# Moving on-chip DMAs out of the narrow block of a SwiGLU, and reordering a context load, in a two-block transformer kernel

## The chip, the cores and the metric

The kernel runs on one core of a Trainium2 chip. The metric is the device time of one execution in microseconds (us), the median of three runs.

## The reference

The kernel computes two stacked blocks on 256 tokens of width 2048, all in float32. The first is a macaron block: `h += 0.5 * swiglu(rmsnorm(h))` (called ffn1 here), then a mixer of a state-space branch and a dilated attention, then a second SwiGLU (ffn2). The second block modulates its normalised inputs by `c @ w_mod + b_mod` (of width 3 x 2048, for two condition vectors), projects a context of 256 tokens and the latent through `w_in`, and runs an mLSTM and an attention over both. The change concerns ffn1, ffn2 and what is prepared beside ffn2:

```python
def swiglu(x, w_gate, w_up, w_down):
    return (jax.nn.silu(x @ w_gate) * (x @ w_up)) @ w_down
# D_MODEL = 2048, D_FF = 5504 = 43 * 128
```

## The kernel before, in words

**Split products.** Each float32 product is made of three TensorE (PE) passes. A value is split into a rounded high part (hi) and a rest (lo), and hi x hi, hi x lo and lo x hi are added up in PSUM (lines 301 to 303, and 1030 to 1032 in the down product).

**The stream of chunks.** All weights pass through the core as one stream of 1059 chunks of 128 x 2 x 512 values (512 KB), numbered through all products. A chunk passes a ring of four slots, in four steps:

- SP issues its load (`load_chunk`), once VectorE (DVE) is done with the chunk four before it (`w_lo_done`).
- ScalarE (ACT) rounds it into `w_hi` (`round_chunk`, line 242), once it has landed and PE has used the chunk four before it (`w_used`).
- DVE forms the rest in `w_lo` (`rest_chunk`, line 249).
- PE multiplies, 12 matmuls a chunk, and counts `w_used`.

The lists of ACT and DVE run ahead of the PE's by `LEAD` = 4 chunks: their step `j` of a block handles chunk `j + 4` of that block, so the last four steps handle the first four chunks of the next block. Every engine works its list in order.

**The ffn.** The 5504 hidden columns go in 11 blocks (`NB`): ten of 512, and a last, narrow one of 384 (`LAST`). A block is a pass of 8 gate chunks and a pass of 8 up chunks. At its end DVE forms silu(gate) x up in PSUM and transposes it in squares of 32 into `gated` (`turn_gated_dve`). 16 on-chip DMAs, the "moves", put the squares in their places in `g_raw` (`move_gated_sp`, line 839). Each move has 32 KB, or 24 KB for the narrow block, in runs of 128 bytes; SP issues them behind the up loads of the next block, two behind each. ACT then rounds the block's four tiles into `g_hi` (`hi_tiles`, line 843: it waits until all 16 moves of the block have landed), and DVE forms `g_lo` (`lo_tiles`, line 847). In the block that follows, `hi_tiles` stands on ACT behind the rounding of chunk 15, and `lo_tiles` on DVE behind the rest of chunk 17, which is the second chunk of what comes next.

**The down product.** It has 4 column blocks (q = 0 to 3) of 22 chunks each. Before its first matmul PE waits for the `lo_tiles` of the first ten blocks:

```python
pe.wait_ge(g_lo_done, NB * (n_use + 1) - 1)
```

The moves of the narrow block itself go behind the down loads 8 to 15 of q = 0. Their tiles are needed from chunk 20 of q = 0 on.

**What runs beside.** GpSimd (POOL) loads tiles of `w_mod` (512 KB each) into a ring of two, and DVE multiplies them into PSUM (`mod_pair_dve`, lines 736 and 739; two operations a tile, eight tiles a pass, one pass a block). The narrow block of ffn1 has no such pass, and the one of ffn2 has one. The last pass stands in the down product of ffn2, q = 0, at steps 4, 6, ..., 18. POOL also loads the 256 context rows in two halves into `ctx_nat`, which lies over `silu_gate` and `gated`. So the first half waits until the moves of the narrow block have landed (`g_moved`), and it is queued on POOL before the last four tiles of `w_mod`. Its statistics, root and normalisation are at steps 16, 18 and 20 of q = 0 (`CX_STATS`, `CX_ROOT`, `CX_NORM`), and PE transposes it from chunk 4 of q = 1 on.

Of the kernel before, what the change touches and what calls it, by code (L numbers as in the profile page):

```python
# [63 lines left out]
LEAD = 4  # L64
# [51 lines left out]
def build(nc, A, out):  # L116
    ctx = ExitStack()
    with ctx:
# [149 lines left out]
        def split_ahead(eng, s0, k, i, nch, first=LEAD, last=None):  # L268

            for j in range(first, nch + LEAD if last is None else last):  # L270
                s = s0 + j
                c = None if i is None else i * k + s
                if eng is nc_act:
                    round_chunk(eng, s, c, None if i is None else i * (k // SLOTS) + s // SLOTS)
                else:
                    rest_chunk(eng, s, c)
# [412 lines left out]
        NB = 11  # L689
        LAST = D_FF - (NB - 1) * BLK  # L690

        MOD_PASSES = {"ffn1": 0, "ffn2": 9}
        MOD_BLOCK = tuple(range(8)) + (8,) + tuple(range(8)) + (9, 10, 11)
        N_MODS = len(MOD_BLOCK)
# [23 lines left out]
        def mod_loads_pool(pool, first, last):  # L718

            for n in range(first, last):  # L720
                if n >= 2:
                    pool.wait_ge(mod_used, 2 * n - 2)
                pool.dma_start(mod_ring[int(n >= 8 * MOD_PASSES["ffn2"])][n % 2][:].rearrange("p (k n) -> p k n", k=2),  # L723
                               cols(A["w_mod_2"], 2 * (n % 8), MOD_BLOCK[n // 8] * BLK)).then_inc(mod_ready[n % 2], 16)
# [56 lines left out]
        def first(b):  # L781
            return isinstance(b, int) and b == 0

        def width(b):
            return LAST if isinstance(b, int) and b == NB - 1 else BLK

# [6 lines left out]
        def ffn_sp(sp, name, w_gate, w_up, w_down, between=None):  # L793
            n_use = int(name == "ffn2")

            def it(b, s, c, p, i, mod):
                for m, w in enumerate((w_gate, w_up)):
                    for j in range(8):
                        if first(b) and m == 0 and between is not None:
                            between(sp, j)  # L800
                        load_chunk(sp, s + 8 * m + j, cols(w, 2 * j, b * BLK, width(b)), c + 8 * m + j)
                        if m and not first(b):
                            move_gated_sp(sp, n_use, b - 1, j)
            ffn_iterations(sp, name, it)
            s1 = AT[name][0] + 16 * NB
            wd = w_down.rearrange("(k p) n -> p k n", p=P)
            for q in range(4):
                for j in range(DOWN_CHUNKS):
                    load_chunk(sp, s1 + q * DOWN_CHUNKS + j, wd[:, 2 * j:min(2 * j + 2, FT), q * BLK:(q + 1) * BLK])
                    if q == 0 and 8 <= j < 16:  # L810
                        move_gated_sp(sp, n_use, NB - 1, j - 8)

        def tiles_of(b):
            return slice(4 * b, min(4 * b + 4, FT)) if isinstance(b, int) else bass.ds(b * 4, 4)
# [12 lines left out]
            dve.transpose(gated[:, 0:n // P, :, :].rearrange("p t h c -> p h t c"),  # L827
                          pst[:, 0:2, 0:n].rearrange("p h (t c) -> p h t c", c=P)).then_inc(g_turned, 1)

        def move_gated_sp(sp, n_use, b, j):  # L830

            if j == 0:
                sp.wait_ge(g_turned, b + (NB * n_use + 1))
            n = width(b) // P
            for pair in range(2 * j, 2 * j + 2):
                src, dst = pair // GROUPS, pair % GROUPS
                o = g_raw[32 * dst:32 * dst + 32, tiles_of(b), :].rearrange("p t (h c) -> p (t h) c", h=2)
                i = gated[32 * src:32 * src + 32, 0:n, :, :].rearrange("p t h c -> p (t h) c")
                sp.dma_start(o[:, :, 32 * src:32 * src + 32], i[:, :, 32 * dst:32 * dst + 32]).then_inc(g_moved, 16)
# [10 lines left out]
        def ffn_act(act, name, n_use):  # L850

            def it(b, s, c, p, i, mod):
                n = width(b)
                if first(b):
                    for j in range(LEAD, 8 + LEAD):
                        round_chunk(act, s + j)
                        first_step_act(act, 2 * n_use, j)
                    act.wait_ge(cn_rstd, 2 * n_use + 1)
                else:
                    split_ahead(act, s, 16, i, 16, LEAD, 8 + LEAD)  # L860
                act.wait_ge(w_used, c + 8)
                act.wait_ge(fetched[1], p + 1)
                for h in range(2):
                    ins = act.activation(silu_gate[:, h, 0:n], acc[:, 0, h, 0:n], ACT.Silu, scale=rstd[:, h:h + 1])
                ins.then_inc(fetched[0], 1)
                split_ahead(act, s, 16, i, 16, 8 + LEAD, 12 + LEAD)
                if not first(b):
                    hi_tiles(act, n_use, b - 1)
                split_ahead(act, s, 16, i, 16, 12 + LEAD, 16 + LEAD)
                if n_use == 0 and first(b):  # L870
                    act.wait_ge(c_loaded, 32)
                    act.activation(c_act[:], c_col[:].rearrange("p v k -> p k v"), ACT.Silu).then_inc(c_silu, 1)
                if n_use == 0 and isinstance(b, int) and b in (0, NB - 1):
                    ssm_params_act(act, int(b > 0))
            ffn_iterations(act, name, it)

        def ffn_dve(dve, name, n_use, loaded=None):
            b0 = NB * n_use

            def it(b, s, c, p, i, mod):  # L880
                n = width(b)
                if first(b):
                    for j in range(LEAD, 8 + LEAD):
                        rest_chunk(dve, s + j)
                        first_step_dve(dve, 2 * n_use, j, loaded)
                    split_ahead(dve, s, 16, i, 16, 8 + LEAD, 16 + LEAD)
                    if n_use == 0:
                        eye32_dve(dve)
                        dve.wait_ge(c_silu, 1)
                else:  # L890
                    for j in range(16):
                        split_ahead(dve, s, 16, i, 16, j + LEAD, j + LEAD + 1)
                        if j == 13:
                            lo_tiles(dve, n_use, b - 1)
                        if mod is not None and j % 2 == 0:
                            mod_pair_dve(dve, n_use, mod, j // 2)
                dve.wait_ge(w_used, c + 16)
                dve.wait_ge(fetched[0], p + 2)
                if not first(b):
                    dve.wait_ge(g_turned, b + b0)  # L900
                for h in range(2):
                    ins = dve.scalar_tensor_tensor(out=pst[:, h, 0:n], in0=acc[:, 1, h, 0:n], scalar=rstd[:, h:h + 1],
                                                   in1=silu_gate[:, h, 0:n], op0=ALU.mult, op1=ALU.mult)
                ins.then_inc(fetched[1], 1)
                turn_gated_dve(dve, n_use, b, p)
                if mod is not None:
                    mod_turn_dve(dve, n_use, mod)
            ffn_iterations(dve, name, it)
# [18 lines left out]
            else:  # L927
                eng.wait_ge(fetched[q // 2], p + NB + 2)

        CX_STATS = ((0, 16), (1, 22))  # L930
        CX_ROOT = ((0, 18), (1, 24))
        CX_NORM = ((0, 20), (1, 25))
        CX_TURN_AT = ((), (4, 6, 8, 10), (2, 4, 6, 8), ())

        def cx_turn_pe(pe, h, g, p0):
# [17 lines left out]
        def cx_step_act(act, q, j):  # L953
            if (q, j) in CX_ROOT:
                act.wait_ge(cn_mean, CX_ROOT.index((q, j)) + 4)
                act.activation(norm_root[:, 0:1], norm_mean[:, 0:1], ACT.Sqrt).then_inc(cn_root, 1)
# [10 lines left out]
        def cx_step_dve(dve, q, j):  # L967
            if q and j == LEAD + 1:
                dve.wait_ge(*((pst_evac, 2 + q // 2) if q % 2 == 0 else (fetched[q // 2], AT["ffn2"][1] + NB + 2)))
                rows_stats_dve(dve, q - 1)  # L970
            if (q, j) in CX_STATS:
                dve.wait_ge(cx_loaded, 16 * (CX_STATS.index((q, j)) + 1))
                for b in range(4):
# [4 lines left out]
                dve.tensor_scalar(norm_mean[:, 0:1], row_mv[:, 0, 1:2], EPS, None, ALU.add).then_inc(cn_mean, 1)  # L978
            if (q, j) in CX_NORM:
                dve.wait_ge(cn_root, CX_NORM.index((q, j)) + 4)  # L980
                steps.did(dve.reciprocal(rstd[:, 0:1], norm_root[:, 0:1]))
# [2134 lines left out]
        def _(pool):  # L3116
# [25 lines left out]
            for dst, name in B2_ROWS:  # L3142
                pool.dma_start(dst, A[name].partition_broadcast(P)).then_inc(b2_consts, 16)
            pool.wait_ge(w_used, AT["ffn2"][0])
            mod_loads_pool(pool, 8 * MOD_PASSES["ffn2"], 8 * N_MODS - 4)
            for h in range(2):
                if h:
                    pool.wait_ge(cx_turned, 4)
                else:
                    pool.wait_ge(g_moved, 2 * NB * MOVED)  # L3150
                pool.dma_start(ctx_nat[:], A["ctx_2"].rearrange("(h p) d -> p h d", p=P)[:, h, :]).then_inc(cx_loaded, 16)
                if h == 0:
                    mod_loads_pool(pool, 8 * N_MODS - 4, 8 * N_MODS)
            pool.wait_ge(cx_turned, 8)
            pool.dma_start(fin_row[:], A["final_norm"].partition_broadcast(P)).then_inc(fin_loaded, 16)
            pool.wait_ge(mod_used, 16 * N_MODS)
# [92 lines left out]
```

## Time and profile before

| | us |
|---|---|
| median of 3 runs | 3180.91 |
| lowest, highest | 3177.61, 3181.41 |
| the profiled execution | 3181.68 |
| its span in the trace | 3179.9 |
| PE busy in the span | 3147.3 (99%) |
| DVE busy | 2104.6 (66%) |
| ACT busy | 1478.6 (46%) |

The rows below come from the profiled execution, in us from the start of the span. A busy PE is not a PE at its peak, because matmuls are pipelined and overlap. In a row of a timeline, the bracket at its end is the idle time of the engine before it, and what ended that. In a row of windows, PEclk is the granted TensorE clock as a share of full speed, and the DMA share is the mean busy share of the core's 16 DMA engines.

### The profile page before, as it was taken

The page shows a single profiled execution, that of the slowest core. Times are in us where ns is not written, and L with a number is a line of the kernel's source. Part 1 is how long each engine was busy: PE and PEld are TensorE (multiplying, and loading weights), DVE is VectorE, ACT ScalarE, POOL GpSimd, SP SyncE. Part 2 cuts the span into 40 slices and gives each one's busy share as a digit, 9 for nine tenths or more (in the row PEclk, how much of TensorE's full clock was granted, in tenths as well). Part 3 has the DMA queues.
Part 4 walks back from the last instruction along what each step waited for, and adds up shares of the span by engine and source line. Part 5 has one row for each costly group of instructions (what it writes and reads, how often), then busy time and mean ns, then how long its engine had stood idle before and what let it go on. Part 6 is the DMA issues. An engine that isn't in the chain of part 4 may idle for free.

```text
span 3179.9 us, 41806 instructions
## 1 busy us (share of the span) xinstructions
PE 3147.3 (99%) x15148; PEld 2595.7 (82%) x15148; DVE 2104.6 (66%) x2530; ACT 1478.6 (46%) x1835; POOL 492.8 (15%) x743
## 2 busy tenths in 40 slices
PE   9999999999999999999999999999999999999998
PEld 8888888888778888888878878888878877888886
DVE  6888875556986678888866554665666755445556
ACT  5444444445346444444444435544454554544443
POOL 1111108948650001111100000000000100000000
PEclk9999999999999999999999999999999999999999
DMA  8999986556453689999976655546866643665664
GB/s 260 295 307 307 301 263 219 187 189 195 133 160 112 197 248 310 302 297 299 288 230 210 196 185 175 169 150 180 161 145 192 187 131 100 182 196 179 212 185 152
DMA packets 411102, 666.67 MB, mean 210 GB/s; under 512 B 114568, under 2 KB 123024, under 8 KB 410304
## 3 DMA queue, kind: packets, MB, share of 16 engines
q1 hardware_dynamic: 384176, 567.21, 56.8%
q0 software_dynamic: 26768, 97.35, 11.7%
q8 instruction: 100, 1.64, 0.2%
q14 instruction: 58, 0.48, 0.0%
HBM read 647.93 MB, written 2.10 MB: 204 GB/s over the span
## 4 chain that ended last, share of the span: by engine, by line
PE 95%; DVE 2%; DMA 1%; ACT 1%; issue 1%; SPq 0%; POOL 0%; ACTq 0%; DVEq 0%; POOLq 0%
PE acc L301 24%; PE acc L303 24%; PE acc L302 24%; PE pst L1030 2%; PE pst L1032 2%; PE pst L1031 2%; PE acc L1030 2%; PE acc L1032 2%; PE acc L1031 2%; PE pst L2779 1%; PE pst L2761 1%; PE pst L2471 1%; DVE w_lo L249 1%; DMA w_raw<-in_ffn_w_up 1%; PE pst L2473 0%
## 5 line engine op out<-in xcount | busy, mean ns | idle before, releaser
L249 DVE TENSOR_TENSOR w_lo<-w_raw,w_hi 128x1024 fp32r<-128x1024 f32 x1059 | 1314.4, 1247 | 889.4 <-ACT w_hi L242 881.9
L242 ACT ACTIVATE w_hi<-w_raw 128x1024 fp32r<-128x1024 f32 x1059 | 1122.0, 1061 | 1418.4 <-PE acc L303 1028.7
L301 PE MATMUL acc<-w_hi,act_hi 128*128 128x512 f32 (+1 forms) x3360 | 1320.4, 393 | 3.3 <-DVE w_lo L249 2.7
L303 PE MATMUL acc<-w_hi,act_lo 128*128 128x512 f32 (+1 forms) x3360 | 1302.3, 388 | 0.0
L302 PE MATMUL acc<-w_lo,act_hi 128*128 128x512 f32 (+1 forms) x3360 | 1300.9, 387 | 0.0
L301 PEld LDWEIGHTS acc<-w_hi,act_hi 128*128 128x128 f32 x3360 | 631.1, 188 | 132.7 <-issue 5.5
L303 PEld LDWEIGHTS acc<-w_hi,act_lo 128*128 128x128 f32 x3360 | 630.7, 188 | 128.0
L302 PEld LDWEIGHTS acc<-w_lo,act_hi 128*128 128x128 f32 x3360 | 631.5, 188 | 122.9 <-issue 0.5
L723 POOL DMA_DIRECT2D mod_ring<-in_w_mod x160 | 115.9, 725 | 914.4 <-DVE pst L739 753.3
L739 DVE SCALAR_TENSOR_TENSOR pst<-mod_ring,c_act,pst 128x512 f32<-128x512 f32 x300 | 226.0, 753 | 17.0 <-DMA mod_ring<-in_w_mod 11.1
L1030 PE MATMUL acc<-w_hi,g_hi 128*128 128x512 f32 x344 | 136.2, 396 | 5.9 <-DVE w_lo L249 3.3
L1032 PE MATMUL acc<-w_hi,g_lo 128*128 128x512 f32 x344 | 135.3, 393 | 0.0
L1031 PE MATMUL acc<-w_lo,g_hi 128*128 128x512 f32 x344 | 135.2, 393 | 0.0
L1030 PE MATMUL pst<-w_hi,g_hi 128*128 128x512 f32 x344 | 134.7, 392 | 0.0
L1032 PE MATMUL pst<-w_hi,g_lo 128*128 128x512 f32 x344 | 134.0, 389 | 0.0
L1031 PE MATMUL pst<-w_lo,g_hi 128*128 128x512 f32 x344 | 133.9, 389 | 0.0
L2444 POOL DMA_DIRECT2D m_bc<-m_rows x16 | 8.6, 540 | 605.8 <-DVE g_col L2242 483.7
L1030 PEld LDWEIGHTS acc<-w_hi,g_hi 128*128 128x128 f32 x344 | 65.4, 190 | 20.6 <-DVE w_lo L249 3.8
L1032 PEld LDWEIGHTS acc<-w_hi,g_lo 128*128 128x128 f32 x344 | 65.4, 190 | 13.9
L1031 PEld LDWEIGHTS acc<-w_lo,g_hi 128*128 128x128 f32 x344 | 65.3, 190 | 13.4
L1032 PEld LDWEIGHTS pst<-w_hi,g_lo 128*128 128x128 f32 x344 | 64.6, 188 | 13.5
L1031 PEld LDWEIGHTS pst<-w_lo,g_hi 128*128 128x128 f32 x344 | 64.6, 188 | 13.2
(468 smaller groups left out, 2399.1 us busy)
## 6 DMA issues: line engine op xcount, KB each, us to landing
w_raw<-in_w_in SPq DMA_DIRECT2D x400, 512.0 KB, 3.7
w_raw<-in_ffn_w_down SPq DMA_DIRECT2D x168, 512.0 KB, 3.9
w_raw<-in_ffn_w_gate SPq DMA_DIRECT2D x160, 512.0 KB, 5.3
w_raw<-in_ffn_w_up SPq DMA_DIRECT2D x160, 512.0 KB, 6.8
mod_ring<-in_w_mod POOLq DMA_DIRECT2D x160, 512.0 KB, 6.2
w_raw<-in_w_out SPq DMA_DIRECT2D x64, 512.0 KB, 3.8
w_raw<-in_w_branch_a SPq DMA_DIRECT2D x32, 512.0 KB, 4.0
w_raw<-in_w_branch_b SPq DMA_DIRECT2D x32, 512.0 KB, 4.6
```

What stands on the lines that cost most here:

```text
L242: act.activation(weight_tiles(s)[0], w_raw[:, s % SLOTS, :], ACT.Copy).then_inc(w_hi_done, 1)
L249: dve.tensor_tensor(lo, w_raw[:, s % SLOTS, :], hi.bitcast(F32), ALU.subtract).then_inc(w_lo_done, 1)
L301: pe.matmul(o, xh, wh, start=k == 0, stop=False)
L302: pe.matmul(o, xh, wl, start=False, stop=False)
L303: mm = pe.matmul(o, xl, wh, start=False, stop=k == 2 * nch - 1)
L723: pool.dma_start(mod_ring[int(n >= 8 * MOD_PASSES["ffn2"])][n % 2][:].rearrange("p (k n) -> p k n", k=2), cols(A["w_mod_2"], 2 * (n % 8), ...
L739: ins = dve.scalar_tensor_tensor(out=part, in0=w, scalar=c, in1=part, op0=ALU.mult, op1=ALU.add)
L1030: pe.matmul(o, gh, wh, start=k == 0, stop=False)
L1031: pe.matmul(o, gh, wl, start=False, stop=False)
L1032: mm = pe.matmul(o, gl, wh, start=False, stop=k == FT - 1)
L2471: pe.matmul(o, decay[:, n % 2, st, th * P:(th + 1) * P], va[:, st, head, :], start=j == 0, stop=False)
L2761: pe.matmul(pst[:, s % 2, :], qb_t[:, head, h * P:(h + 1) * P], keys_t[:, head // 4, :], start=True, stop=True).then_inc(a2_scores, 1)
```

## The change

The moves of the tenth block (b = 9) used to be issued behind the 8 up loads of the narrow block, two behind each. Now one goes behind each of these, and the other 8 go behind the first four loads of the down product, two behind each. In the narrow block, `hi_tiles` stands two chunks later on ACT (behind the rounding of the second down chunk), and `lo_tiles` two steps later on DVE (behind the rest of the fourth down chunk). This holds in ffn1 and ffn2. In ffn2, POOL issues all tiles of `w_mod` first and then the first half of the context rows, whose statistics, root and normalisation move to steps 21, 23 and 25 of q = 0.

```diff
@@ ffn_sp: behind the loads of the up pass
-                        if m and not first(b):
-                            move_gated_sp(sp, n_use, b - 1, j)
+                        if m and last(b):
+                            move_gated_sp(sp, n_use, b - 1, (j,))
+                        elif m and not first(b):
+                            move_gated_sp(sp, n_use, b - 1, (2 * j, 2 * j + 1))
@@ ffn_sp: behind the loads of the down product
-                    if q == 0 and 8 <= j < 16:
-                        move_gated_sp(sp, n_use, NB - 1, j - 8)
+                    if q == 0 and j < 4:
+                        move_gated_sp(sp, n_use, NB - 2, (8 + 2 * j, 9 + 2 * j))
+                    elif q == 0 and 8 <= j < 16:
+                        move_gated_sp(sp, n_use, NB - 1, (2 * j - 16, 2 * j - 15))
@@ move_gated_sp
-            if j == 0:
+            if 0 in pairs:
                 sp.wait_ge(g_turned, b + (NB * n_use + 1))
@@ ffn_act
-                split_ahead(act, s, 16, i, 16, 8 + LEAD, 12 + LEAD)
+                hi_at = 14 if last(b) else 12
+                split_ahead(act, s, 16, i, 16, 8 + LEAD, hi_at + LEAD)
                 if not first(b):
                     hi_tiles(act, n_use, b - 1)
-                split_ahead(act, s, 16, i, 16, 12 + LEAD, 16 + LEAD)
+                split_ahead(act, s, 16, i, 16, hi_at + LEAD, 16 + LEAD)
@@ ffn_dve
-                        if j == 13:
+                        if j == (15 if last(b) else 13):
                             lo_tiles(dve, n_use, b - 1)
@@ context rows
-        CX_STATS = ((0, 16), (1, 22))
-        CX_ROOT = ((0, 18), (1, 24))
-        CX_NORM = ((0, 20), (1, 25))
+        CX_STATS = ((0, 21), (1, 22))
+        CX_ROOT = ((0, 23), (1, 24))
+        CX_NORM = ((0, 25), (1, 25))
@@ POOL
-            mod_loads_pool(pool, 8 * MOD_PASSES["ffn2"], 8 * N_MODS - 4)
+            mod_loads_pool(pool, 8 * MOD_PASSES["ffn2"], 8 * N_MODS)
...
-                if h == 0:
-                    mod_loads_pool(pool, 8 * N_MODS - 4, 8 * N_MODS)
```

## Rows read from the trace of the kernel before

**Rows 1.** The page: busy time of each engine, share of the span, instructions.

```profile
PE 3147.3 (99%) x15148; PEld 2595.7 (82%) x15148; DVE 2104.6 (66%) x2530; ACT 1478.6 (46%) x1835; POOL 492.8 (15%) x743
```

**Rows 2.** PE, timeline, narrow block's end and down product: start, duration, line, idle before.

```profile
480.87 0.34 PE L303 MATMUL acc<-w_hi,act_lo 128*128 128x384 f32 x1
481.41 0.50 PE L1030 MATMUL acc<-w_hi,g_hi 128*128 128x512 f32 x1 [0.20 <-DVE g_lo L847]
...
1556.92 0.45 PE L301 MATMUL acc<-w_hi,act_hi 128*128 128x384 f32 x1 [2.24 <-DVE w_lo L249]
...
1565.70 0.34 PE L303 MATMUL acc<-w_hi,act_lo 128*128 128x384 f32 x1
1568.42 0.50 PE L1030 MATMUL acc<-w_hi,g_hi 128*128 128x512 f32 x1 [2.38 <-DVE g_lo L847]
...
1609.05 0.50 PE L1030 MATMUL acc<-w_hi,g_hi 128*128 128x512 f32 x1 [3.34 <-DVE w_lo L249]
```

**Rows 3.** DVE, timeline, both narrow blocks' ends and the last modulation pass.

```profile
474.58 1.23 DVE L249 TENSOR_TENSOR w_lo<-w_raw,w_hi 128x1024 fp32r<-128x1024 f32 x1 [0.17 <-ACT w_hi L242]
...
1562.29 2.36 DVE L249 TENSOR_TENSOR w_lo<-w_raw,w_hi 128x1024 fp32r<-128x1024 f32 x2
1564.56 1.54 DVE L739 SCALAR_TENSOR_TENSOR pst<-mod_ring,c_act,pst 128x512 f32<-128x512 f32 x2
1566.01 1.22 DVE L249 TENSOR_TENSOR w_lo<-w_raw,w_hi 128x1024 fp32r<-128x1024 f32 x1
1567.15 1.22 DVE L847 TENSOR_TENSOR g_lo<-g_raw,g_hi 128x1024 fp32r<-128x1024 f32 x1
...
1606.32 1.55 DVE L739 SCALAR_TENSOR_TENSOR pst<-mod_ring,c_act,pst 128x512 f32<-128x512 f32 x2 [9.07 <-DMA mod_ring<-in_w_mod]
```

**Rows 4.** ACT, timeline, chunks of the wide and narrow block, and both ends.

```profile
445.28 1.06 ACT L242 ACTIVATE w_hi<-w_raw 128x1024 fp32r<-128x1024 f32 x1 [1.66 <-PE acc L303]
...
454.26 1.06 ACT L242 ACTIVATE w_hi<-w_raw 128x1024 fp32r<-128x1024 f32 x1 [1.02 <-PE acc L303]
...
474.45 1.04 ACT L843 ACTIVATE g_hi<-g_raw 128x1024 fp32r<-128x1024 f32 x1
...
481.59 1.06 ACT L242 ACTIVATE w_hi<-w_raw 128x1024 fp32r<-128x1024 f32 x1 [0.21 <-DMA w_raw<-in_ffn_w_down]
...
1560.72 1.05 ACT L843 ACTIVATE g_hi<-g_raw 128x1024 fp32r<-128x1024 f32 x1
...
1570.43 1.06 ACT L242 ACTIVATE w_hi<-w_raw 128x1024 fp32r<-128x1024 f32 x1 [3.27 <-DMA w_raw<-in_ffn_w_down]
```

**Rows 5.** SP and POOL, timelines: last moves in ffn2's narrow block; context and modulation loads.

```profile
1554.68 1.26 SPq L839 DMA_DIRECT2D g_raw<-gated  x2
...
1599.12 0.57 POOL L3151 DMA_DIRECT2D ctx_nat<-in_ctx  x1 [15.62 <-DMA g_raw<-gated]
1599.67 1.43 POOL L723 DMA_DIRECT2D mod_ring<-in_w_mod  x2
```

**Rows 6.** Landing of the moves, ffn1 (454 to 480 us), then ffn2 (1536 to 1575 us).

```profile
DMA to landing us min/median/max: 2.0/3.5/4.0
...
DMA to landing us min/median/max: 2.9/5.5/7.1
```

**Rows 7.** Windows: us, busy of PE, PEld, DVE, ACT, POOL; PEclk; DMA share; GB/s.

```profile
460.00:464.00 4.00, 4.00 (x25) 4.00 (x24) 2.37 (x2) 1.25 (x2) 0.00 (x0) 1.00 0.94 211
...
1546.00:1550.00 4.00, 4.00 (x25) 4.00 (x24) 3.80 (x4) 1.22 (x3) 0.72 (x1) 1.00 1.08 321
...
1558.00:1562.00 4.00, 3.80 (x22) 3.48 (x21) 3.71 (x5) 3.31 (x4) 0.72 (x1) 1.00 0.82 253
...
1570.00:1574.00 4.00, 4.00 (x13) 3.15 (x12) 3.60 (x6) 1.93 (x2) 0.72 (x1) 0.65 1.02 386
...
1610.00:1615.00 5.00, 5.00 (x17) 3.95 (x16) 4.96 (x7) 0.00 (x0) 0.72 (x1) 0.66 0.99 302
...
1700.00:1760.00 60.00, 60.00 (x274) 49.66 (x273) 38.12 (x47) 28.94 (x38) 1.07 (x2) 1.00 0.64 217
```

More of the change, by code:

```diff
@@ L782, in first, with last @@
             return isinstance(b, int) and b == 0
+        def last(b):
+            return isinstance(b, int) and b == NB - 1
         def width(b):
@@ L828, in turn_gated_dve, with move_gated_sp @@
                           pst[:, 0:2, 0:n].rearrange("p h (t c) -> p h t c", c=P)).then_inc(g_turned, 1)
-        def move_gated_sp(sp, n_use, b, j):
-            if j == 0:
+        def move_gated_sp(sp, n_use, b, pairs):
+            if 0 in pairs:
                 sp.wait_ge(g_turned, b + (NB * n_use + 1))
             n = width(b) // P
-            for pair in range(2 * j, 2 * j + 2):
+            for pair in pairs:
                 src, dst = pair // GROUPS, pair % GROUPS
```

## The prediction

> **What bounds the kernel now.** I read the page first: PE is busy for 3147.3 of 3179.9 us [rows 1], so the change can win at most what PE loses, and it loses whatever empties PE. Then I read PE's timeline for the gaps at the two places that the change touches. In ffn1 the narrow block runs into the down product almost without a gap: its last matmul starts at 480.87, the down product at 481.41 [rows 2]. In ffn2 PE idles 2.24 us inside the narrow block's up pass, 2.38 us ahead of the down product (for `g_lo`), and 3.34 us at 1609 [rows 2]. The timeline of DVE shows where the last one begins: DVE stood 9.07 us for a tile of `w_mod` [rows 3]. The timeline of POOL shows why: that tile was queued behind the context load, which had waited 15.62 us for the narrow block's moves [rows 5]. The windows show the price in clock: after the gap of 3.34 us the granted clock fell to 0.66 over 5 us, so PE ran at the lower level (1.2 GHz) for two thirds of them and lost 0.34 x 5 = 1.7 us. After the gap of 2.38 us it fell to 0.65 over 4 us, a loss of 1.4 us. After the gap of 2.24 us it stayed at 1.00 [rows 7].
>
> The narrow block also loads the DMA engines. With the moves they stand at a share of 0.94 in ffn1, and at 1.08 in ffn2, where the tiles of `w_mod` come too; a stretch with weights alone has 0.64 at the same 217 GB/s [rows 7].
>
> **Part 1: `lo_tiles` behind the rest of the fourth down chunk.** This is the part that decides. Call T the end of PE's work on the narrow block. PE starts the down product only when the tenth block's `lo_tiles` is done. Before, that stood behind the rest of the second down chunk, whose slot comes free when PE still has two narrow chunks to do. Now it stands behind the rest of the fourth, and ACT may round the fourth only when PE has used the last narrow chunk, because it takes that chunk's slot. So PE must run empty: after T come one rounding (1.06), one rest (1.23) and `lo_tiles` (1.22) [rows 3, 4], 3.5 us in which PE has nothing that it may start. That is a floor. Behind the waiting DVE instruction stand the gating of the narrow block and the rests of the fifth down chunk on, but PE then has four chunks ready (4 x 2.72 us, the interval of ACT's rounding of wide chunks: 1.66 idle + 1.06 [rows 4]), so nothing more is late there.
>
> **Part 2: `hi_tiles` waits for moves that are issued later.** ACT's new order is: round the second down chunk, `hi_tiles`, round the third, round the fourth. `hi_tiles` waits for all 16 moves, and the last two are now issued behind the load of the fourth down chunk, which SP may issue only when DVE is done with the last narrow chunk. Call M the time at which the last move has landed.
>
> In ffn1, the rest of the last narrow chunk ended at 474.58 + 1.23 = 475.8 [rows 3]. Nothing starves there in the new order, and PE sets the pace: four chunks of 2.08 us (1.02 + 1.06 [rows 4]) before T = 481.04 (480.87 plus a matmul's 0.17), and then a rounding and a rest, gives 475.2. The load and the first move take SP 0.4 + 0.6 (half of 1.26 [rows 5]), so the last move goes out at 476.2. Moves in ffn1 landed in 2.0 to 4.0 us, median 3.5 [rows 6]; I take 4.0, since the loads among them are now of 512 and not 384 KB. M = 480.2. From there: `hi_tiles` 1.04, two roundings of 1.06, a rest 1.23, `lo_tiles` 1.22 [rows 3, 4], 5.5 us with the usual overlap of 0.1 between neighbours. The down product starts at 485.7 and not at 481.41: **+4.3 us** (floor 481.04 + 3.5, +3.1; with ffn2's median landing of 5.5, +5.8). A gap of 4.6 us is longer than both after which the clock fell, so I add the **1.7 us** of the gap of 3.34 us (bounds 0 and twice that).
>
> In ffn2, the rest of the last narrow chunk ended at about 1563.5 (the first half of the pair at 1562.29 [rows 3]); with less to move it can come up to 2.3 us earlier. The last move goes out 1.0 us later, at 1562.2 to 1564.5, and lands 2.9 to 7.1 us later, median 5.5 [rows 6]: M between 1565.1 and 1571.6. I take 1569.5, near the top, for this reason: before, the fourth down load landed at 1570.4, when ACT took it [rows 4], and by then the DMA engines had carried the 8 up loads, 16 moves and four down loads. The new order asks them for the same set before `hi_tiles` can run, and they were near full all the way (1.08, 0.82, 1.02 [rows 7]). From M on come `hi_tiles` 1.05, a rounding 1.06, a rest 1.22, the eighth modulation pair 1.54, which stands between the third and the fourth rest, a rest 1.22 and `lo_tiles` 1.22, less 0.2 of overlap: 7.1 us. The down product starts at 1576.6 and not at 1568.42: **+8.2 us** (from +3.8 to +10.3 with the ends of M; the floor is T, at best 1563.6 with the stall of 2.24 gone, plus 3.5 and the half of the pair that sticks out, 0.7: 1567.8, -0.6). The clock already fell here after the smaller gap, so I add nothing (bounds -1.4 and +1.7).
>
> The Trainium skill ("DMA: Bandwidth & Descriptors", section "Queues, rings and completion order") states that each DMA engine consumes the descriptors of a ring in order, so moves wait for the loads queued ahead of them. By that rule M cannot lie much ahead of the fourth load's landing, and the total stays as below; by the shortest landing of a row, 2.9 us, the total would be 4.4 us less. No run here shows the order of descriptors in a ring.
>
> **Part 3: eight moves fewer in the narrow up pass.** This relieves the up loads. In ffn1 PE did not stall there: nothing. In ffn2 the stall of 2.24 us should shrink or go. I count nothing for it, because the next thing that is late is M, and the new start of the down product is counted from M in absolute time, with the earlier rest already in its bounds.
>
> **Part 4: tiles of `w_mod` ahead of the context rows.** The last four tiles go out as their ring slots come free, so the 9.07 us on DVE go, and with them PE's 3.34 us and the 1.7 us of clock: **-5.0 us** (bounds -5.2 and 0, if something else holds DVE). The context load now goes out behind the last tile, after the sixth pair (step 14), about seven chunks (19 us) before its statistics at step 21. DVE idles some 1.5 us in a plain chunk here (2.72 less a rest of 1.22), and the four statistics, root and normalisation at steps 21 to 25 stand where PE has about two chunks ready, with the first use at chunk 4 of q = 1. I cost this at nothing; without that cover it is one gap of 2 to 3 us.
>
> **Sum.** 4.3 + 1.7 + 8.2 - 5.0 = +9.2 us on the profiled execution's 3181.7 (span 3179.9). That execution is 0.8 us above the median of 3180.9, so the forecast for the median is 3190.1.
>
> **The rivals.** *The moves land early.* ffn1 at its floor plus the clock, 3.1 + 1.7; ffn2 at the lower end of M, +3.8; -5.0 for the tiles: +3.6, or 3184.5. For it: in ffn1 a move landed in 2.0 us. Against it: the median of 5.5 us in ffn2. *The drain is hidden (faster).* If M is never the last thing, ffn2 starts its down product at T + 4.2 with its up stall gone: -0.6, and its clock drop with it, -1.4; ffn1 +3.1 without a clock loss; the tiles -5.0: -3.9, or 3177.0. It decides from M below 1567.8 - 7.1 = 1560.7 in ffn2, while I have the last move issued at 1562.2 at the earliest; the relief of the narrow block would have to bring its rests forward by far more than its stall. Even this is only 0.12% below. *The drain is deep.* M at 1571.6 in ffn2 (+10.3) with 1.7 more of clock, ffn1 +5.8 and 1.7, -5.0: +14.5, or 3195.4. For it: the fourth load took until 1570.4 with no moves around it. *The tile stall stays*, since another wait holds DVE: +14.2, 3195.1. Against it: the wait's releaser is plainly the tile's DMA, issued just behind the context load.
>
> The Trainium skill ("TensorE: Matmul & The Clock Gate", section on the clock gate) gives 1.2 GHz as the level of an idle array. [...]
>
> **How the numbers follow.** Forecast 0.57, early landing 0.25, hidden drain 0.05, deep drain 0.10, tile stall 0.03. The range goes from 3183 (just below the early landing) to 3196. What a measurement can tell from no change is 0.2%, 6.4 us: slower means above 3187.3. The forecast's case falls there nearly always, the deep ones always, the early landing seldom: slower 0.68, same 0.29, faster 0.03.
>
> **What would show it.** PE's largest waits should be the first L1030 of both ffns, for `g_lo`: about 4.5 us in ffn1 with a granted clock below 1 behind it, and about 10 us in ffn2, with `hi_tiles` on ACT waiting for the moves and coming at about 480 and 1569.5. The wait of DVE for `mod_ring` and PE's gap at 1609 should be gone. I am wrong if PE enters the down product of ffn1 with a gap below 3 us, if `hi_tiles` never waits for the moves, or if the late context steps open a gap at the start of q = 1.

## The result, and the profile after

| | before | after |
|---|---|---|
| median of 6 runs, us | 3179.97 | 3192.98 |
| lowest, highest | 3177.61, 3181.41 | 3190.39, 3196.81 |
| profiled execution, its span | 3181.68, 3179.9 | 3196.81, 3195.0 |

The change makes the kernel 0.42% slower: the ratio is 1.0042, with a 95% interval of 1.003 to 1.0055, or 13.0 us between the medians. The forecast was 9.2 us slower, and the time lies in the range.

The profiled execution of after is the slowest of its six, so its span is 15.1 us longer and not 13. Where the rest lies is read off the chain that ended last (start, duration, what): a gate product after ffn2, which the change doesn't touch, starts 13.54 us later than before. The last 1.6 us come later, in untouched code. The row of before:

```profile
1857.43 3.59 PE pst L2140 x64
```

and of after:

```profile
1870.97 3.59 PE pst L2148 x64
```

PE has the same instructions as before (page of after: busy time and count; before [rows 1]). It is busy for only 2.7 us longer, and 1.6 of these lie behind the gate product, in untouched code, where the granted clock was 0.99 over the whole stretch (1.00 before):

```profile
PE 3150.0 (99%) x15148; PEld 2597.8 (81%) x15148; DVE 2104.1 (66%) x2530; ACT 1476.4 (46%) x1835; POOL 490.0 (15%) x743
```

So the 13.5 us are gaps, and clock lost behind them, but for 0.5 at the start of the execution (below). PE's timeline of after, at the places of [rows 2]; line 1038 of after is line 1030 of before:

```profile
481.41 0.34 PE L303 MATMUL acc<-w_hi,act_lo 128*128 128x384 f32 x1
...
487.73 0.80 PE L1038 MATMUL acc<-w_hi,g_hi 128*128 128x512 f32 x1 [5.97 <-DVE g_lo L854]
...
491.31 0.63 PE L1040 MATMUL acc<-w_hi,g_lo 128*128 128x512 f32 x1
...
1565.06 0.44 PE L301 MATMUL acc<-w_hi,act_hi 128*128 128x384 f32 x1 [1.84 <-DVE w_lo L249]
...
1573.85 0.34 PE L303 MATMUL acc<-w_hi,act_lo 128*128 128x384 f32 x1
...
1586.85 0.79 PE L1038 MATMUL acc<-w_hi,g_hi 128*128 128x512 f32 x1 [12.66 <-DVE g_lo L854]
1587.44 0.63 PE L1039 MATMUL acc<-w_lo,g_hi 128*128 128x512 f32 x1
```

In ffn1 the narrow block's last matmul now starts at 481.41. That is 0.54 us later than before, but this offset stands from the start of the execution on (the first product starts at 9.71 before and at 10.24 after), so it is none of the change's. The down product starts at 487.73: a gap of 5.97 us where there had been 0.20. Behind it the matmuls stand 0.43 us apart instead of 0.23, up to 491.7. Ten such intervals cost 2.0 us. From there on everything up to ffn2's narrow block is 8.33 us late: ACT rounds the chunk at that block's entry at 1529.58 before and at 1537.91 after. In ffn2 the up pass still stalls in this execution (1.84 us, 2.24 before), and the gap ahead of the down product is 12.66 us (2.38 before). After this there is no gap in q = 0: the one of 3.34 us at the `w_mod` tile is gone.

What PE waited for is on ACT and DVE. ACT's timeline of after (line 850 is `hi_tiles`; before [rows 4]):

```profile
477.69 1.06 ACT L242 ACTIVATE w_hi<-w_raw 128x1024 fp32r<-128x1024 f32 x1 [1.02 <-PE acc L303]
482.14 1.06 ACT L850 ACTIVATE g_hi<-g_raw 128x1024 fp32r<-128x1024 f32 x1 [3.40 <-DMA g_raw<-gated]
483.10 1.99 ACT L242 ACTIVATE w_hi<-w_raw 128x1024 fp32r<-128x1024 f32 x2
...
1574.36 1.06 ACT L242 ACTIVATE w_hi<-w_raw 128x1024 fp32r<-128x1024 f32 x1 [4.42 <-DMA w_raw<-in_ffn_w_down]
1579.81 1.06 ACT L850 ACTIVATE g_hi<-g_raw 128x1024 fp32r<-128x1024 f32 x1 [4.40 <-DMA g_raw<-gated]
1580.77 1.99 ACT L242 ACTIVATE w_hi<-w_raw 128x1024 fp32r<-128x1024 f32 x2
```

`hi_tiles` waits 3.40 and 4.40 us for the moves, where it had not waited at all. The two roundings (483.10 and 1580.77, x2) stand behind it. DVE's timeline of after (line 854 is `lo_tiles`; before [rows 3]):

```profile
474.62 1.23 DVE L249 TENSOR_TENSOR w_lo<-w_raw,w_hi 128x1024 fp32r<-128x1024 f32 x1 [0.85 <-ACT w_hi L242]
...
484.18 2.36 DVE L249 TENSOR_TENSOR w_lo<-w_raw,w_hi 128x1024 fp32r<-128x1024 f32 x2 [4.17 <-ACT w_hi L242]
486.45 1.22 DVE L854 TENSOR_TENSOR g_lo<-g_raw,g_hi 128x1024 fp32r<-128x1024 f32 x1
...
1570.09 2.35 DVE L249 TENSOR_TENSOR w_lo<-w_raw,w_hi 128x1024 fp32r<-128x1024 f32 x2
...
1581.85 1.22 DVE L249 TENSOR_TENSOR w_lo<-w_raw,w_hi 128x1024 fp32r<-128x1024 f32 x1 [5.18 <-ACT w_hi L242]
1582.99 1.54 DVE L739 SCALAR_TENSOR_TENSOR pst<-mod_ring,c_act,pst 128x512 f32<-128x512 f32 x2
1584.43 1.22 DVE L249 TENSOR_TENSOR w_lo<-w_raw,w_hi 128x1024 fp32r<-128x1024 f32 x1
1585.57 1.22 DVE L854 TENSOR_TENSOR g_lo<-g_raw,g_hi 128x1024 fp32r<-128x1024 f32 x1
```

In ffn1, DVE has two rests and `lo_tiles` from 484.18 on, and in ffn2 a rest, the modulation pair, a rest and `lo_tiles` from 1581.85 on: the chain that the prediction laid out from the landing of the last move. From the start of `hi_tiles` to PE it takes 5.6 us (482.14 to 487.73) and 7.0 us (1579.81 to 1586.85). The last moves on SP, after:

```profile
475.98 0.60 SPq L224 DMA_DIRECT2D w_raw<-in_ffn_w_down  x1
476.62 1.31 SPq L846 DMA_DIRECT2D g_raw<-gated  x2
...
1570.47 1.33 SPq L846 DMA_DIRECT2D g_raw<-gated  x2
1571.85 0.63 SPq L224 DMA_DIRECT2D w_raw<-in_ffn_w_down  x1
1572.52 1.43 SPq L846 DMA_DIRECT2D g_raw<-gated  x2
```

and the landing of the moves in ffn1 (468 to 485 us) and ffn2 (1564 to 1590 us):

```profile
DMA to landing us min/median/max: 3.5/4.2/4.8
...
DMA to landing us min/median/max: 3.3/5.7/6.5
```

The windows of after (columns as in [rows 7]) show the clock behind the gap of ffn1, the DMA share in the up pass of ffn2, and the clock while PE stood in ffn2:

```profile
488.00:492.00 4.00, 4.00 (x10) 3.13 (x11) 2.07 (x4) 0.29 (x2) 3.20 (x15) 0.50 0.45 163
...
1558.00:1562.00 4.00, 3.88 (x22) 3.56 (x21) 2.69 (x3) 2.00 (x3) 0.72 (x1) 1.00 1.06 350
1578.00:1582.00 4.00, 0.00 (x0) 0.00 (x0) 0.15 (x1) 2.19 (x3) 0.00 (x0) 0.50 0.95 342
```

### The profile page after: what moved, and what is told of

Read it like the earlier page. It is cut to its first block, busy times and chain, and to the rows that moved or that the text cites. A ratio compares the mean times of both kernels' runs of the same rounds, so it can differ in the third digit from the quotient of the medians.

```text
span 3195.0 us, 41806 instructions
## 1 busy us (share of the span) xinstructions
PE 3150.0 (99%) x15148; PEld 2597.8 (81%) x15148; DVE 2104.1 (66%) x2530; ACT 1476.4 (46%) x1835; POOL 490.0 (15%) x743
## 4 chain that ended last, share of the span: by engine, by line
PE 95%; DVE 2%; issue 1%; DMA 1%; ACT 1%; SPq 0%; POOL 0%; ACTq 0%; DVEq 0%; POOLq 0%
PE acc L301 24%; PE acc L303 24%; PE acc L302 24%; PE acc L1038 3%; PE acc L1040 2%; PE acc L1039 2%; PE pst L1038 2%; PE pst L1040 2%; PE pst L1039 2%; PE pst L2787 1%; PE pst L2769 1%; PE pst L2479 1%; DVE w_lo L249 1%; PE pst L2481 0%; PE pst L1664 0%
## 5 line engine op out<-in xcount | busy, mean ns | idle before, releaser
L1040 PEld LDWEIGHTS pst<-w_hi,g_lo 128*128 128x128 f32 x344 | 64.6, 188 | 13.5
L1039 PEld LDWEIGHTS pst<-w_lo,g_hi 128*128 128x128 f32 x344 | 64.6, 188 | 13.2
```

What stands on the lines that cost most here:

```text
L1039: pe.matmul(o, gh, wl, start=False, stop=False)
L1040: mm = pe.matmul(o, gl, wh, start=False, stop=k == FT - 1)
```

## The experiments

All ratios are against the kernel before, run beside the experiments on the same chip in five rounds. Differences between two experiments are differences of their ratios, times 3181 us. A ratio is known to some 0.1% (3 to 4 us), so a difference of two to about 5 us; what is smaller is read from the traces, and a trace is a single execution.

### The context part alone

```diff
-            mod_loads_pool(pool, 8 * MOD_PASSES["ffn2"], 8 * N_MODS - 4)
+            mod_loads_pool(pool, 8 * MOD_PASSES["ffn2"], 8 * N_MODS)
...
-                if h == 0:
-                    mod_loads_pool(pool, 8 * N_MODS - 4, 8 * N_MODS)
...
-        CX_STATS = ((0, 16), (1, 22))
+        CX_STATS = ((0, 21), (1, 22))
...
```

> Only the context part of the change: all w_mod tiles ahead of the context rows, the context steps at 21, 23, 25; moves, hi_tiles and lo_tiles as before. Theory (the parts add up, the drain is the loss and this part is the gain): 5 us faster than before, about 3175, without DVE's wait of 9.07 us for mod_ring and without PE's gap of 3.34 us in q = 0. Rival (the late context steps cost what the tiles give): within 1 us of before, with a new gap at the start of q = 1.

Measured: 3176.58 beside 3181.64, ratio 0.9985 (0.9976 to 0.9994), 5 us faster. PE's waits (what, for what: us in total, times, longest) hold only one at line 1030, the old one ahead of the down product of ffn2; the gap at the tile is gone, and none came at q = 1:

```profile
PE acc L1030 <- DVE g_lo L847: 2.8, 1, 2.8
```

### The moves and the order alone

The change without the edit above.

> Only the moves and the order of hi_tiles and lo_tiles, in both ffns; context part as before. Theory: before + 18 us, about 3198 (the change's 13 us plus the 5 us that the context part gives), with gaps of 6 us in ffn1 and 12.7 us in ffn2 at the start of the down product and the gap of 3.34 us at w_mod still there. Rival (the longer gap gives the w_mod tile time to land, so the two parts overlap): before + 13 us, about 3193, with no gap at w_mod.

Measured: ratio 1.0055 (1.0041 to 1.0068), 17.5 us slower. PE's waits hold both the two gaps at the door of the down product and the one at the tile:

```profile
PE acc L1038 <- DVE g_lo L854: 18.0, 2, 12.4
PE acc L1038 <- DVE w_lo L249: 3.6, 1, 3.6
```

Less the context part's 4.8 us (0.15%) that is 12.7, and the change measures 13.4 by its ratio, so the parts add up within the noise. The rival, that the long gap would cover the late tile, is out: the gap of 3.6 us is still there.

This run has the same moves and order as the change up to the down product, and its trace differs from that of after in ffn2. The up pass doesn't stall there, and `hi_tiles` and the down product come earlier:

```profile
1576.05 1.06 ACT L850 ACTIVATE g_hi<-g_raw 128x1024 fp32r<-128x1024 f32 x1 [4.47 <-DMA g_raw<-gated]
...
1583.08 0.80 PE L1038 MATMUL acc<-w_hi,g_hi 128*128 128x512 f32 x1 [12.36 <-DVE g_lo L854]
```

Counted from the first matmul of the narrow block (1537.22 here, 1537.65 in after, 1529.32 before), the down product starts 45.9 us later here, 49.2 in after and 39.1 before.

### The order alone, with the moves where they were

The context part, and `hi_tiles` and `lo_tiles` at their late places, with all 16 moves behind the up loads.

```diff
# on top of the context part
+                hi_at = 14 if last(b) else 12
...
-                        if j == 13:
+                        if j == (15 if last(b) else 13):
```

> The context part and the late places of hi_tiles and lo_tiles, but all 16 moves of the tenth block stay behind the up loads of the narrow block. Theory (late lo_tiles alone empties PE; late moves lengthen it): gaps of about 3.6 us in ffn1 and 7 to 8 us in ffn2 at the start of the down product, clock lost in both; about 10 us above the context part alone, near 3185. Rival (only the late moves cost, the order by itself is free since the moves have long landed): the same time as the context part alone, near 3175, and gaps below 1 us in ffn1 and 2.4 us in ffn2.

Measured: ratio 1.0019 (1.001 to 1.0028), 0.34% or 10.8 us above the context part alone. PE's timeline:

```profile
485.05 0.80 PE L1034 MATMUL acc<-w_hi,g_hi 128*128 128x512 f32 x1 [3.60 <-DVE g_lo L850]
...
1576.04 0.79 PE L1034 MATMUL acc<-w_hi,g_hi 128*128 128x512 f32 x1 [7.45 <-DVE g_lo L850]
```

The moves have long landed here (`hi_tiles` does not wait), and PE still stands for 3.60 us in ffn1: one rounding, one rest and `lo_tiles`, the floor of the prediction's part 1 (3.5). In ffn2 it is 7.45 us, because the fourth down chunk's load (ACT waits 1.07 us for it) and the modulation pair (1.54 us) are also in the way. So of the 18.0 us of gaps in the run before, 11.05 are there by the order alone; the late moves lengthen the gaps from there to 5.97 and 12.66.

### The whole change with `lo_tiles` early

```diff
-                        if j == (15 if last(b) else 13):
+                        if j == 13:
```

> The whole change, but lo_tiles stays behind the rest of the second down chunk as before. Theory: PE starts the down product 2.3 us after the last move has landed (hi_tiles and lo_tiles) and not 5.5 (ffn1) or 7.1 us (ffn2) after it; hi_tiles starts at the same times as in the change; 3.2 + 4.8 = 8 us faster than the change, near 3185. Rival (the fourth chunk's rest is not in the chain, since DVE reaches it while ACT waits for the moves): the same time as the change, near 3193.

Measured: ratio 1.0011 (1.0002 to 1.002), 0.31% or 9.9 us below the change. `hi_tiles` on ACT still waits for the moves:

```profile
482.84 1.06 ACT L850 ACTIVATE g_hi<-g_raw 128x1024 fp32r<-128x1024 f32 x1 [3.74 <-DMA g_raw<-gated]
...
1574.29 1.06 ACT L850 ACTIVATE g_hi<-g_raw 128x1024 fp32r<-128x1024 f32 x1 [4.53 <-DMA g_raw<-gated]
```

PE starts 2.4 us behind it in both ffns, where it was 5.6 and 7.0:

```profile
485.21 0.50 PE L1038 MATMUL acc<-w_hi,g_hi 128*128 128x512 f32 x1 [3.10 <-DVE g_lo L854]
...
1576.65 0.80 PE L1038 MATMUL acc<-w_hi,g_hi 128*128 128x512 f32 x1 [8.37 <-DVE g_lo L854]
```

So the roundings, rests and the pair between `hi_tiles` and `lo_tiles` were in the chain. What is left of the gap is the late landing.

### The change, with PE's wait moved to where the tiles are used

```diff
-            pe.wait_ge(g_lo_done, NB * (n_use + 1) - 1)
+            pe.wait_ge(g_lo_done, NB * (n_use + 1) - 2)
...
+                    if q == 0 and j == DOWN_CHUNKS - 4:
+                        pe.wait_ge(g_lo_done, NB * (n_use + 1) - 1)
```

> The whole change, and PE waits for the tenth block's lo_tiles at down chunk 18 (where its tiles are first used) and not before the first. Theory (the gap exists only because of that one wait at the door): no gap in ffn1 and no clock lost there, 8 us back; in ffn2 the third down chunk is still rounded behind hi_tiles, so PE stalls some 7 us in two places (at the third and the fifth down chunk) instead of 12.7 in one, 5 us back; together about 13 us below the change, near 3180. Rival (the chunks behind hi_tiles are as late as lo_tiles): gaps of 4 us in ffn1 and 10 us in ffn2 at the third down chunk, within 4 us of the change.

Measured: ratio 0.9986 (0.9977 to 0.9995), 0.56% or 17.8 us below the change, where 13 were expected. ffn1 has no gap at all, though `hi_tiles` comes as late as in the change (482.34; 482.14 there). In ffn2 the second down chunk is 0.53 us late, the third, rounded behind `hi_tiles`, 3.60, and the fifth 0.88:

```profile
1566.43 0.50 PE L1040 MATMUL acc<-w_hi,g_hi 128*128 128x512 f32 x1 [0.53 <-DVE w_lo L249]
...
1573.05 0.50 PE L1040 MATMUL acc<-w_hi,g_hi 128*128 128x512 f32 x1 [3.60 <-DVE w_lo L249]
...
1581.32 0.50 PE L1040 MATMUL acc<-w_hi,g_hi 128*128 128x512 f32 x1 [0.88 <-DVE w_lo L249]
```

This shows the cause: the same late moves cost nothing in ffn1, and in ffn2 5.0 us of gaps and some clock (the granted clock was 0.62 from 1573 to 1577), once PE does not stop at the door for tiles that it first uses 18 chunks later.

### The moves ahead of the down loads

```diff
+                    if q == 0 and j < 4:
+                        move_gated_sp(sp, n_use, NB - 2, (8 + 2 * j, 9 + 2 * j))
                     load_chunk(sp, s1 + q * DOWN_CHUNKS + j, ...)
-                    if q == 0 and j < 4:
-                        move_gated_sp(sp, n_use, NB - 2, (8 + 2 * j, 9 + 2 * j))
```

> The whole change, but each pair of moves of the first four down loads is issued ahead of its load and not behind it. Theory (moves land late because they stand behind a 512 KB load in the same queue): the last move goes out some 2.2 us earlier and lands within about 3.5 us in ffn1 and 5 us in ffn2 instead of 4.8 and 6.5, so hi_tiles starts 3.5 us earlier in both; ffn1 falls to its floor (3.6 us gap), ffn2 to about 8.5 us; 7 us below the change. Rival (landing is set by all the bytes on the way, whatever their order): the time from issue to landing stays, hi_tiles starts 2.2 us earlier; 3 to 4 us below the change.

Measured: ratio 1.0029 (1.0018 to 1.004), 0.13% or 4.1 us below the change. That is the rival's size, but the ratios alone do not tell it from the theory's 7 us. The gaps do: together they are 3.5 us shorter than in after. ffn1 fell to its floor, as the theory said, and ffn2 stayed far above the 8.5 us that it gave:

```profile
485.02 0.79 PE L1038 MATMUL acc<-w_hi,g_hi 128*128 128x512 f32 x1 [3.73 <-DVE g_lo L854]
...
1581.09 0.79 PE L1038 MATMUL acc<-w_hi,g_hi 128*128 128x512 f32 x1 [11.44 <-DVE g_lo L854]
```

SP's last pair of moves:

```profile
474.64 1.26 SPq L846 DMA_DIRECT2D g_raw<-gated  x2
...
1566.24 1.35 SPq L846 DMA_DIRECT2D g_raw<-gated  x2
```

and `hi_tiles` on ACT:

```profile
479.11 1.06 ACT L850 ACTIVATE g_hi<-g_raw 128x1024 fp32r<-128x1024 f32 x1 [0.82 <-DMA g_raw<-gated]
...
1574.05 1.06 ACT L850 ACTIVATE g_hi<-g_raw 128x1024 fp32r<-128x1024 f32 x1 [2.78 <-DMA g_raw<-gated]
```

In ffn1 the second move of the pair goes out at 475.3 (before the swap 477.3) and `hi_tiles` starts 3.8 us later (4.8). Of the 3.0 us by which `hi_tiles` is earlier, 0.4 are the start of this execution (its first product is at 9.81, that of after at 10.24), 1.6 come from the earlier issue, and 1.0 from the shorter landing. In ffn2 it goes out at 1566.9 (1566.24 and half of 1.35), and `hi_tiles` starts 7.1 us later (6.5 in the change): the landing was not shorter. So my theory holds for 1.0 of 2.6 us in ffn1 and not in ffn2. There the DMA engines are full (a share of 1.03 from 1566 to 1570, and 1.07 to 1574), which fits the rival, that all the bytes on the way set the landing; no run shows it by itself. The Trainium skill's rule that a ring is consumed in order ("DMA: Bandwidth & Descriptors", section "Queues, rings and completion order") fits the 1.0 us in ffn1, and this run shows no more of it.

### The context part with the late wait, and two ways to place the tiles

First, the context part alone with PE's late wait, and moves and tiles as before:

> The context part alone, with PE's wait for the tenth block's lo_tiles at down chunk 18; moves, hi_tiles and lo_tiles as in the kernel before. Theory: the gap of 2.85 us in ffn2 and its clock loss of about 1.5 us go, DVE's gating of the narrow block then makes the fifth down chunk some 1 to 2 us late; about 3 us below the context part alone. Rival (PE meets the same delay at the next chunk): the same time as the context part alone.

Measured: ratio 0.997 (0.9959 to 0.9981), 9.5 us faster than before and 0.15% or 4.8 us below the context part alone. The gap of 2.85 us is gone, and the late fifth down chunk that I expected is not there. Of the gaps about the end of ffn2's narrow block, only short ones in the up pass are left, and the granted clock stayed at 1.00 about them (1556 to 1568):

```profile
1557.95 0.45 PE L301 MATMUL acc<-w_hi,act_hi 128*128 128x384 f32 x1 [0.71 <-DVE w_lo L249]
...
1561.15 0.44 PE L301 MATMUL acc<-w_hi,act_hi 128*128 128x384 f32 x1 [0.82 <-DVE w_lo L249]
...
1563.74 0.44 PE L301 MATMUL acc<-w_hi,act_hi 128*128 128x384 f32 x1 [0.23 <-DVE w_lo L249]
```

Then, on top of it, `hi_tiles` and `lo_tiles` of the tenth block behind the ninth down chunk:

```diff
-                if not first(b):
+                if not first(b) and not last(b):
                     hi_tiles(act, n_use, b - 1)
...
-                        if j == 13:
+                        if j == 13 and not last(b):
                             lo_tiles(dve, n_use, b - 1)
...
+                    if q == 0 and j == 4 + LEAD:
+                        hi_tiles(act, n_use, NB - 2)
...
+                    if q == 0 and j == 4 + LEAD:
+                        lo_tiles(dve, n_use, NB - 2)
```

> As the run before it (context part, PE's wait at chunk 18), and the tenth block's hi_tiles and lo_tiles stand in the down product, behind the ninth chunk of q = 0 on ACT and DVE; all 16 moves stay in the narrow block. Theory: 1.05 us of ACT and 1.2 us of DVE leave the crowded end of the narrow block, so the remaining gap at the fifth down chunk closes too; 1 to 2 us below the run before it. Rival (there is nothing left to win there): the same time.

Measured: ratio 0.9971 (0.9959 to 0.9983), no difference that can be told from the run before. That fits the rival, and the gap at the fifth down chunk that this was to close was not there; but 1 to 2 us either way lie inside the intervals. Last, the same placing with the moves as in the change, beside a second run of the one just told:

> The whole change with its moves behind the first four down loads, PE's wait for the tenth block's lo_tiles at down chunk 18, and hi_tiles and lo_tiles of that block behind the ninth chunk of q = 0. Theory (with the wait gone from the door, spreading the moves is worth what the narrow block's up pass stalls): the gap of 3.6 us at the third down chunk that the change with the late wait still has is gone, and the up pass of ffn2's narrow block stalls less than with all 16 moves there; 3170 to 3172, 1 to 2 us below the kernel of the next run. Rival (spreading wins nothing, the DMA work is only moved by some us): the same time as the next run, with the stalls of the up pass now at the first down chunks.

> The same kernel as the last run of the call before (context part, all 16 moves in the narrow block, tiles in the down product, late wait), beside the one above on the same chip. Theory: 1 to 2 us above the run above. Rival: the same time.

Measured: 0.9973 (0.9963 to 0.9983) with the moves spread, and 0.9968 (0.9956 to 0.998) with all 16 in the narrow block: no difference that can be told. The up pass of the first still stalls: in PE's waits, line 301 has 2.2 us,

```profile
PE acc L301 <- DVE w_lo L249: 2.2, 3, 1.7
```

beside 2.1 us in the second:

```profile
PE acc L301 <- DVE w_lo L249: 2.1, 6, 1.0
```

So with the late wait, taking eight moves out of the narrow block wins nothing that these runs can tell; the 1 to 2 us of the theory lie inside the intervals. The last four runs (0.9968 to 0.9973) are the fastest of all, 9 to 10 us below the kernel before and 22 to 24 below the change.

## Why the prediction was right

The forecast named the mechanism and the sign; the term for ffn1 was too small.

**Part 1 (the drain) was right.** PE empties because the fourth down chunk takes the slot of the last narrow chunk. The floor of 3.5 us is the 3.60 us of the order alone.

**Part 2 (late moves) was right in kind, and short in size in ffn1.** There the term was mis-sized: it gave +4.3, and the start of the down product moved by 487.73 - 481.41 - 0.54 = 5.8 us. The rest of the last narrow chunk came as forecast (475.85, less the 0.54, for 475.2). But SP took 1.45 us to the last move (0.60 for the load and 0.65 for a move, and a little between) and not 1.0, and that move took 4.8 us to land and not 4.0. The moves alone have nearly the same gap there (5.68 us, 5.97 in after). By the rows the rest would come at 475.0 and not at the 475.2 of the forecast, which changes little.

For ffn2 it gave +8.2; in the profiled execution the start moved by 1586.85 - 8.33 - 1568.42 = 10.1 us. There `hi_tiles` came at 1571.5 (1579.81 less 8.33), 2.0 later than the 1569.5 I chose, and at the upper bound of 1571.6. The last narrow rest ended only 0.5 us earlier than before (1571.3 less 8.33, for 1563.5), where I had allowed up to 2.3. The last move went out 2.0 us behind it and not 1.0, at 1564.9, because SP was still issuing the pair of moves before (to 1571.80), and it took 6.5 us, where the median of the rows was 5.5.

But the trace of after is the slowest of its six executions, and three experiments run the same ffn2 up to `hi_tiles`. From the first matmul of the narrow block to `hi_tiles` it takes 42.2 us in after, and 38.8, 39.7 and 40.3 in the moves alone, with `lo_tiles` early and with the late wait, where the up pass doesn't stall; the forecast had 40.2. So that the term of ffn2 was too small is not shown. The term came out at 10.1 us in after and at 6.8 in the moves alone (45.9 less 39.1), on both sides of the forecast.

The clock term was +1.7 in ffn1, and 2.0 were lost; nothing in ffn2, where 0.4 more were lost than before. That it came so near is partly luck: behind shorter gaps of 3.60 and 3.73 us in ffn1, two of the experiments lost 1.3 and 2.9 us.

**Part 3 (fewer moves in the up pass) was counted at nothing.** In the profiled execution that holds: T in ffn2 was 1574.0 - 8.33 = 1565.7, for 1565.9 before, with a DMA share of 1.06 from 1558 to 1562. Other executions differ. From its first to its last matmul the narrow block of ffn2 took 36.2 us in after, 35.8 in the last run with the moves spread, and 33.2 to 33.4 in the other four with eight moves there; it took 36.4 before, and 34.0 to 37.3 in the five experiments with all 16. So the relief may well be there; single traces do not show it. In the change PE then waits at the door all the same. The prediction's row for the moves in ffn1 also has 211 GB/s and not the 217 that the text calls the same.

**Part 4 (tiles ahead of the context rows) was right**: -5.0 forecast, about -5 measured alone, with no gap from the late steps.

**Sum.** 5.8 + 2.0 + 10.1 + 0.4 - 5.1 = 13.2, for the 13.0 of the profiled executions (13.54 less the 0.54 of the start); the forecast had 9.2. That the medians are also 13.0 apart is partly chance, as the profiled execution of after is its slowest. The interval of the ratio is 9.5 to 17.5 us, so the forecast's size lies just below it.

Of the rivals, the early landing and the hidden drain are out by the waits of `hi_tiles`, and the tile stall that stays by the first experiment. The deep drain came nearest in the profiled execution: M in ffn2 was its M (1571.6), ffn1 had its +5.8, and its 14.5 us are nearer to the measured 13.0 than the forecast's 9.2. In the moves alone M in ffn2 was 3.3 us earlier, and there the forecast's M is the nearer one.

On the clock, what the Trainium skill ("TensorE: Matmul & The Clock Gate", section "Part 1: The HAM clock gate") gives as the level of an idle array, 1.2 GHz, is what the trace of after shows: behind the gaps of 5.97 and 12.66 us the first matmul already ran at the lower level (the granted clock was 0.50 from 1578 to 1582, while PE still stood). After the shorter gaps of before, it fell only when PE was back at work.

## What to carry to other kernels

A wait at the door of a product, for operands that are first used far inside it, turns every delay of these operands into an empty engine: put the wait at the first use before moving anything else. When a step is put behind a later chunk of a ring, look up which chunk must be used before that chunk's slot is free; if it is the last one that the consumer has, the consumer runs dry by the whole chain behind it. And for a transfer that is issued last behind other loads, take a landing near the longest of its kind and not the median: in after the last move took 4.8 and 6.5 us, with medians of 4.2 and 5.7.

## What was not expected of the hardware

In after, a gap of about 6 us cost as much clock as one of 13: behind both, ten intervals ran at the lower level, 2.0 us lost. After the gaps of 2.38 and 3.34 us in the kernel before, eight such intervals followed (1.4 to 1.7 us by the windows). But the length of a gap did not settle the loss. Behind the 3.60 us of the order alone (ffn1) the first matmul already ran at the lower level, and about 1.3 us were lost by 488.1; behind the 3.73 us of the moves ahead (ffn1) the lower level lasted to 491.4 (the granted clock was 0.50 from 485 to 490), and about 2.9 us were lost; and behind the 3.60 us of the late wait (ffn2) PE restarted at the higher level and fell to the lower 1 us later.

The narrow block of ffn2, with the DMA engines full (a share of up to 1.08), took between 33.2 and 37.3 us in the twelve traces. That spread from one execution to the next is larger than any difference that eight moves more or less can be shown to make.
